# An even layer's attention chain and convolution groups in a new order, and the experts' sums and first item's rows by another way

**Profiler page.** How to read it: one execution, slowest core, us unless ns; L and a number is a source line. 1 busy time by engine, 2 the same in 40 slices (tenths; PEclk the granted TensorE clock), 3 DMA queues, 4 the chain that set the end, 5 groups by cost and what they waited for, 6 DMA issues and landing times.

```text
span 1791.7 us, 24418 instructions
## 1 busy us (share of the span) xinstructions
PE 1697.6 (95%) x9352; PEld 1453.0 (81%) x9352; DVE 1300.9 (73%) x1096; ACT 1050.0 (59%) x916; POOL 125.4 (7%) x107
## 2 busy tenths in 40 slices
PE   5996989999999998979999999999999999999889
PEld 4974989999999987868878878788788788787766
DVE  4865355544964466458888888888888888888997
ACT  4424244434343275437787777777877877878655
POOL 2014000000001000010000000000000000000750
PEclk9997699999998899969999999999999999999999
DMA  7515049855557332739999999999999999999984
GB/s 257 182 61 167 1 154 363 270 177 189 176 189 257 124 104 80 270 123 380 338 375 392 364 366 379 357 382 368 351 396 363 358 391 350 374 375 352 370 302 150
DMA packets 237366, 491.67 MB, mean 274 GB/s; under 512 B 8733, under 2 KB 66337, under 8 KB 237040
## 3 DMA queue, kind: packets, MB, share of 16 engines
q1 hardware_dynamic: 227800, 456.56, 71.2%
q0 software_dynamic: 9504, 34.24, 5.8%
HBM read 463.29 MB, written 27.95 MB: 274 GB/s over the span
## 4 chain that ended last, share of the span: by engine, by line
PE 85%; DVE 7%; ACT 4%; issue 3%; DMA 1%; ACTq 0%; SPq 0%; DVEq 0%
PE bank L668 25%; PE bank L669 24%; PE bank L670 24%; DVE WL L1610 2%; PE bank L979 2%; PE bank L810 1%; PE bank L916 1%; PE bank L1173 1%; DVE WL L1586 1%; ACT WH L1505 1%; DMA ring<-in_w_in_even 1%; PE bank L1137 1%; PE bank L967 1%; ACT WH L1233 1%; ACT L1505 1%
## 5 line engine op out<-in xcount | busy, mean ns | idle before, releaser
L1610 DVE TENSOR_TENSOR WL<-moe_MORE,WH 128x2048 fp32r<-128x2048 f32 x192 | 450.9, 2353 | 85.0 <-ACT WH L1505 83.5
L1505 ACT ACTIVATE WH<-moe_MORE 128x2048 fp32r<-128x2048 f32 x192 | 367.5, 1918 | 165.0 <-PE bank L670 164.9
L1610 DVE TENSOR_TENSOR WL<-ring,WH 128x2048 fp32r<-128x2048 f32 x144 | 338.4, 2355 | 57.5 <-ACT WH L1505 57.4
L668 PE MATMUL bank<-WH,moe_XEH 128*128 128x512 f32 x896 | 361.3, 403 | 9.5 <-DVE WL L1610 6.5
L670 PE MATMUL bank<-WH,moe_XEL 128*128 128x512 f32 x896 | 355.0, 396 | 0.0
L669 PE MATMUL bank<-WL,moe_XEH 128*128 128x512 f32 x896 | 354.9, 396 | 0.0
L1505 ACT ACTIVATE WH<-ring 128x2048 fp32r<-128x2048 f32 x144 | 275.9, 1918 | 95.5 <-PE bank L670 95.5
L668 PE MATMUL bank<-HH,WH 128*128 128x264 f32 x960 | 282.9, 295 | 17.8 <-DVE HL L1604 12.0
L1586 DVE TENSOR_TENSOR WL<-ring,WH 128x2048 fp32r<-128x2048 f32 x80 | 181.1, 2263 | 137.7 <-ACT WH L1233 137.5
L669 PE MATMUL bank<-HL,WH 128*128 128x264 f32 x960 | 277.4, 289 | 0.0
L670 PE MATMUL bank<-HH,WL 128*128 128x264 f32 x960 | 276.8, 288 | 0.0
(11 more groups left out here) (337 smaller groups left out, 1919.6 us busy)
## 6 DMA issues: line engine op xcount, KB each, us to landing
moe_MORE<-in_moe_w_gate SPq DMA_DIRECT2D x72, 1024.0 KB, 6.6
moe_MORE<-in_moe_w_up SPq DMA_DIRECT2D x72, 1024.0 KB, 6.9
ring<-in_moe_w_down SPq DMA_DIRECT2D x64, 1024.0 KB, 6.8
moe_MORE<-in_moe_w_down SPq DMA_DIRECT2D x48, 1024.0 KB, 6.4
ring<-in_moe_w_gate SPq DMA_DIRECT2D x40, 1024.0 KB, 6.0
ring<-in_moe_w_up SPq DMA_DIRECT2D x40, 1024.0 KB, 6.8
ring<-in_w_in_odd SPq DMA_DIRECT2D x24, 1024.0 KB, 5.4
ring<-in_ffn_w_gate SPq DMA_DIRECT2D x11, 1024.0 KB, 8.6
```

Source lines behind the costliest of these rows:

```text
L668: mm(out, lh, rh, start=start, stop=False)
L1505: func(WH[:, q % WRING, :], chunk(q), ACT.Copy).then_inc(s_hi, 1)
L1610: V.tensor_tensor(WL[:, q % WRING, :], chunk(q), full(WH[:, q % WRING, :]), ALU.subtract)\
```

**Timings so far.**

| | us |
|---|---|
| median of 3 runs | 1792.99 (1792.06 to 1793.48) |
| the profiled execution | 1793.41 |
| its span, first to last instruction | 1791.7 |
| TensorE busy | 1697.6 (95%) |
| VectorE busy | 1300.9 (73%) |
| ScalarE busy | 1050.0 (59%) |
| GpSimd busy | 125.4 (7%) |

**Reference program.**

```python
# even layer
a, gate, q, k, v = split(rmsnorm(x) @ w_in)
c = silu(layernorm(causal_depthwise_conv(a * sigmoid(gate), width=31)))
q, k = rmsnorm per head (8 heads of 64)
z = q k^T / 8 + bias                       # samples: against 256 cached positions
log_keep = where(mask, log_sigmoid(-z), 0)
weights = exp(log_sigmoid(z) + suffix_sum(log_keep) - log_keep) * mask
x = x + concat(c, weights @ v) @ w_out
x = x + swiglu(rmsnorm(x))
# odd layer
x = x + retention(rmsnorm(x))
h = rmsnorm(x)
x = x + sum over the 2 best of 8 experts: gate_e * swiglu_e(h)
```

**Modification.** Even layer: TensorE's list has groups 0 and 1 ahead of the spreads, group 2 between `spread_q(3)` and `spread_q(4)`, groups 3, 4 and 5 behind the last query and ahead of the suffix sums, group 6 between suffix sums 3 and 4, and group 7 behind them. The convolution's means come among the heads' sums and behind them, the second ahead of all sample sums. ScalarE makes its first Abs, Exp, Ln pass ahead of the second four logits, with a buffer of its own for each half (LL), and copies the convolution (CA) behind the weights. VectorE's CD comes behind the masks. GpSimd issues the K pages ahead of taps 6 and 7, and 14 of the 16 V pages ahead of its wait for the last group. QS and KQ lie elsewhere.

Experts: OH and its products leave. SP loads the first item's rows too, behind chunk 8 of item 0, once the six writes have landed. OL is turned, and GT copied, ahead of the first item. GpSimd's twelve operations leave; VectorE makes the sums after the last item, in each half of the columns six scalar_tensor_tensor ahead of the three adds.

```diff
-QS = A[0:NS, 2080:2080 + SBW]
-KQ = A[:, 1056:1056 + 2 * SBW].rearrange("p (a b) -> p a b", b=SBW)
+QS = RS[0:NS, :, :].rearrange("p a t -> p (a t)")[:, 0:SBW]
+KQ = A[:, 0:2 * SBW].rearrange("p (a b) -> p a b", b=SBW)
+LL = [L, nc.alloc_sbuf_tensor_at("even_L1", [P, ZP // 2 + ZS], F32, offset=rows_at)]
...
+def av_bank(hp):
+
+    return (5, 6, 7, 1)[hp]
...
+            if isinstance(it, int) and c == X_FIRST:
+                rows_in(0, (s_rows, 16 * 2 * NT))
             if not isinstance(it, int) and c == Y_BACK:
                 rows_out(it - 1, s_yst)
             if c == X_NEXT:
-                if isinstance(it, int):
-                    sp.wait_ge(s_rows, 16 * 2 * NT)
                 rows_in(it + 1, (s_xtp, it + 1))
...
-    for g in range(2 * CGT):
+    for g in range(6):
         spread_taps(g)
     for b in range(4, NS):
         pool.wait_ge(s_kq, b - 3)
         pages(b, cache_k)
+    for g in range(6, 2 * CGT):
+        spread_taps(g)
...
-    pool.wait_ge(s_cg, 2 * CGT)
-    pool.wait_ge(s_ut, 1)
     pool.wait_ge(s_qn, 2 * HP)
-    for b in range(4, NS - 1):
+    for b in range(4, NS - 2):
         pages(b, cache_v)
     for b in range(4):
         pool.wait_ge(s_kq, b + 5)
         pages(b, cache_v)
+    pool.wait_ge(s_cg, 2 * CGT)
+    pool.wait_ge(s_ut, 1)
+    pages(NS - 2, cache_v)
     pool.wait_ge(s_cd, 1)
     pages(NS - 1, cache_v)
...
-    pool.wait_ge(s_xr, 2 * NT)
-    for t in range(NT):
-        rows = slice(0, TOK[t])
-        y0, y1 = YO[rows, t, :], SPARE[t][rows, :]
-        pool.wait_ge(s_gy[t], 32)
-        for c, y in enumerate((y0, y1)):
-            nc.gpsimd.tensor_tensor(y, y, GE[rows, t, 2 + c:3 + c].to_broadcast([TOK[t], D]), ALU.mult)\
-                .then_inc(s_pre, 1)
-        pool.wait_ge(s_pre, 4 * t + 2)
-        nc.gpsimd.tensor_tensor(y0, y0, y1, ALU.add).then_inc(s_pre, 1)
-        pool.wait_ge(s_pre, 4 * t + 3)
-        nc.gpsimd.tensor_tensor(y0, y0, XR[t][rows, :], ALU.add).then_inc(s_pre, 1)
...
+    conv(0)
+    conv(1)
...
         mm(PB[6 + n % 2][:, 0:T], SPREAD[:, n * P:(n + 1) * P], RS[0:2 * H, 1, :],
            start=True, stop=True).then_inc(s_qms, 1)
-        if n % 2:
-            conv(n // 2)
...
-    conv(4)
+    spread_q(3)
+    conv(2)
+    spread_q(4)
     for h in range(4, H):
         scores_even(h)
-    for b in range(3, NS):
-        if b < 6:
-            conv(2 + b)
+    for b in range(5, NS):
         spread_q(b)
-
-    pe.wait_ge(s_conv, 2)
-    for c in range(CT):
-        last = mm(PB[4][:, 0:T], const_("mean_ch"), CA[:, c, :], start=(c == 0), stop=(c == CT - 1))
-    last.then_inc(s_cm, 1)
-
-    for h in range(H + 1):
+    conv(3)
+    conv(4)
+
+    def suffix(h):
...
-    pe.wait_ge(s_la, H - 1)
-    pe.wait_ge(s_cq, 1)
-    for c in range(CT):
-        last = mm(PB[2][:, 0:T], const_("mean_ch"), CQ[:, c, :], start=(c == 0), stop=(c == CT - 1))
-    last.then_inc(s_cm, 1)
-
-    pe.wait_ge(s_kq, NS)
-    for h in range(H):
-        if h % 4 == 0:
-            pe.wait_ge(s_a, h // 4 + 1)
+
+    conv(5)
+    for h in range(4):
+        suffix(h)
+    conv(6)
+    for h in range(4, H + 1):
+        suffix(h)
+    conv(7)
+
+    def attend(h):
+
+        pe.wait_ge(s_a, h // 4 + 1)
         o = HD * (h % 2)
-        out = PB[4 + h // 2][o:o + HD, :]
+        out = PB[av_bank(h // 2)][o:o + HD, :]
         a = A[:, h * ZW:(h + 1) * ZW]
         mm(out[:, 0:SEQ], VT[:, 0, h * HD:(h + 1) * HD], a[:, 0:SEQ], start=True, stop=False)
         mm(out[:, P:SEQ], VT[:, 1, h * HD:(h + 1) * HD], a[:, SEQ:ZW], start=False, stop=True)\
             .then_inc(s_av, 1)
+
+    pe.wait_ge(s_kq, NS)
+    pe.wait_ge(s_la, H + 1)
+    for h in range(4):
+        attend(h)
+    pe.wait_ge(s_conv, 2)
+    for c in range(CT):
+        last = mm(PB[4][:, 0:T], const_("mean_ch"), CA[:, c, :], start=(c == 0), stop=(c == CT - 1))
+    last.then_inc(s_cm, 1)
+    for h in range(4, H):
+        attend(h)
+    for b in range(NS):
+        if b == 2:
+            pe.wait_ge(s_cq, 1)
+            for c in range(CT):
+                last = mm(PB[2][:, 0:T], const_("mean_ch"), CQ[:, c, :], start=(c == 0), stop=(c == CT - 1))
+            last.then_inc(s_cv, 1)
+        if b < 4:
+            pe.wait_ge(s_kv[b], 32 * 3)
...
         if half == 1:
-            last.then_inc(s_lg, 1)
+            last.then_inc(s_lf, 1)
...
-    pe.wait_ge(s_oh, 1)
-    pe.wait_ge(s_hx, 2 * NT)
-    for k in range(DK):
-        for t in range(NT):
-            last = mm(PB[2 if k < 4 else 7][:, (k % 4) * P:(k % 4 + 1) * P],
-                      HX[0:TOK[t], t, k * P:(k + 1) * P], OH[0:TOK[t], t, :],
-                      start=(t == 0), stop=(t == NT - 1))
-    last.then_inc(s_xtp, 1)
...
     def turn_in(it):

-        pe.wait_ge(s_xl, it * 16)
+        pe.wait_ge(s_xl, it * 16 + 16)
         for k in range(DK):
             last = turn(PB[k // 4][:, (k % 4) * P:(k % 4 + 1) * P], XG[:, k * P:(k + 1) * P], ident)
         last.then_inc(s_xtp, 1)

+    pe.wait_ge(s_hx, 2 * NT)
+    pe.wait_ge(s_last, 1)
+    for t in range(NT):
+        last = turn(PB[7][:, t * P:t * P + TOK[t]], OL[0:TOK[t], t, :], ident[0:TOK[t], 0:TOK[t]])
+    last.then_inc(s_turn, 1)
+    turn_in(0)
...
-    pe.wait_ge(s_last, 1)
-    for t in range(NT):
-        last = turn(PB[7][:, t * P:t * P + TOK[t]], OL[0:TOK[t], t, :], ident[0:TOK[t], 0:TOK[t]])
-    last.then_inc(s_turn, 1)
...
-    for h in range(H):
+    def logits(h):
+
         act.wait_ge(s_z, h + 1)
         func(Z[:, h * ZW:(h + 1) * ZW], PB[h % 4][:, 0:ZW], ACT.Identity, bias=bias[:, h:h + 1],
              scale=HD ** -0.5).then_inc(s_zev, 1)

+    def log_keep(g):
+
+        part = slice(g * ZP // 2, ZP // 2 if g == 0 else ZP + ZS)
+        l = LL[g][:, 0:part.stop - part.start]
+        act.wait_ge(s_zev, 4 * (g + 1))
+        if g == 1:
+            act.wait_ge(s_zs, 1)
+        func(l, Z[:, part], ACT.Abs).then_inc(s_ach, 1)
+        act.wait_ge(s_ach, 2 * g + 1)
+        func(l, l, ACT.Exp, scale=-1.0).then_inc(s_ach, 1)
+        act.wait_ge(s_ach, 2 * g + 2)
+        func(l, l, ACT.Ln, bias=1.0).then_inc(s_ln, 1)
+
+    def weights(g):
+
+        part = slice(g * ZP // 2, ZP // 2 if g == 0 else ZP + ZS)
+        act.wait_ge(s_la, 4 if g == 0 else H + 1)
+        func(A[:, part], A[:, part], ACT.Exp).then_inc(s_exp, 1)
+
+    for h in range(4):
+        logits(h)
+    log_keep(0)
+    for h in range(4, H):
+        logits(h)
+    log_keep(1)
+    weights(0)
+    weights(1)
     act.wait_ge(s_cg, 2 * CGT)
     for c in range(2):
         func(CA[:, c, 0:SEQ], PB[4][:, c * SEQ:(c + 1) * SEQ], ACT.Identity,
              bias=param_("conv_b")[:, c:c + 1]).then_inc(s_conv, 1)
...
-    step = 0
-    for g in range(2):
-        part = slice(g * ZP // 2, ZP // 2 if g == 0 else ZP + ZS)
-        act.wait_ge(s_zev, 4 * (g + 1))
-        if g == 1:
-            act.wait_ge(s_zs, 1)
-        for src, f, kw in ((Z, ACT.Abs, {}), (L, ACT.Exp, dict(scale=-1.0)), (L, ACT.Ln, dict(bias=1.0))):
-            if step % 3:
-                act.wait_ge(s_ach, step - step // 3)
-            n = part.stop - part.start
-            if step == 3:
-                act.wait_ge(s_lk, 1)
-            func(L[:, 0:n], src[:, part] if src is Z else L[:, 0:n], f, **kw).then_inc(s_ln if f == ACT.Ln else s_ach, 1)
-            step += 1
     act.wait_ge(s_cd, 1)
     func(CQ, CD, ACT.Square).then_inc(s_cq, 1)
-    for g in range(2):
-        part = slice(g * ZP // 2, ZP // 2 if g == 0 else ZP + ZS)
-        act.wait_ge(s_la, 4 if g == 0 else H + 1)
-        func(A[:, part], A[:, part], ACT.Exp).then_inc(s_exp, 1)
-    act.wait_ge(s_cm, 2)
+    act.wait_ge(s_cv, 1)
     func(RS[:, 0, :], PB[2][:, 0:T], ACT.Sqrt, bias=eps).then_inc(s_crt, 1)
     ln_b = param_("ln_b")
...
-    def copy_in(it, banks=(0, 1)):
+    def copy_in(it):
         act.wait_ge(s_xtp, it + 1)
         for i in range(2):
-            func(XEH[:, 4 * i:4 * i + 4, :], PB[banks[i]][:, :].rearrange("p (k n) -> p k n", n=P), ACT.Copy)\
+            func(XEH[:, 4 * i:4 * i + 4, :], PB[i][:, :].rearrange("p (k n) -> p k n", n=P), ACT.Copy)\
                 .then_inc(s_xeh, 1)

-    copy_in(0, (2, 7))
+    copy_in(0)
...
     for g in range(2):
         part = slice(g * ZP // 2, ZP // 2 if g == 0 else ZP + ZS)
         dve.wait_ge(s_ln, g + 1)
-
-        link(V.scalar_tensor_tensor(out=A[:, part], in0=Z[:, part], scalar=0.0, in1=L[:, 0:part.stop - part.start],
+        dve.wait_ge(s_cg, 3 + g)
+
+        link(V.scalar_tensor_tensor(out=A[:, part], in0=Z[:, part], scalar=0.0, in1=LL[g][:, 0:part.stop - part.start],
                                     op0=ALU.min, op1=ALU.subtract))
-        link(V.scalar_tensor_tensor(out=Z[:, part], in0=Z[:, part], scalar=0.0, in1=L[:, 0:part.stop - part.start],
+        link(V.scalar_tensor_tensor(out=Z[:, part], in0=Z[:, part], scalar=0.0, in1=LL[g][:, 0:part.stop - part.start],
                                     op0=ALU.max, op1=ALU.add))
         mask(Z, g, s_lk)
```

(46 more changed lines are left out.)

17 lines of the change are left out of this document (9 added, 8 removed).

**After the run.** Change in run time: -1.8%.

The changed kernel takes **1762.18 us** (median; 1761.32 to 1763.17), the kernel before beside it 1793.24; the ratio is **0.9819, interval 0.9801 to 0.9837**. Forecast were 1758.5 and a range of 1753 to 1768.

What follows compares the result with a forecast made beforehand. TensorE, back to back in the experts' items, was taken as the bound, so gains lay where it waits or runs slowly. 21.5 + 15.6 - 2.7 + 0.4 = 34.8 less gave 1758.5 us, own range 1753 to 1764, 80% range 1753 to 1768.

Steps and rivals of the forecast that it cites:

- the forecast's walk: Even layer's attention: new order stepped through with old durations, value products starting at 164.5 and not 186.0 us.
- part 1: Even layer's attention chain: reordered groups and passes start the value products 21.5 us earlier, bounds 14 to 24.
- part 3: VectorE's end: twelve added scalar_tensor_tensor, first six hidden, second six not; 2.7 us more, bounds 2.2 and 3.5.
- part 4: First item's rows through DRAM instead of one-hot products: 0.4 us less, bounds 3 less and 6.7 more.
- Part 2: Last item: removing twelve GpSimd operations gives back its whole excess, 15.6 us, bounds 13 and 16.
- the samples: VectorE's attention loop: eight samples at 2.51 us and a 0.29 scaling, 116.4 to 136.8 if none waits.
- the sign of being wrong: Attention stretch: a granted clock of one half between 108 and 160 us would show the forecast wrong.
- The pair at 2.12: Spreads in the earlier trace: a pair at half clock, which the forecast said three idle microseconds after group 0 brought.
- Rival 1: Attention chain only half as much shorter, from TensorE's lower clock or a late page: 7 to 12 us, chance 0.15.
- The check by TensorE's own work: Attention stretch: TensorE's work totals 60 us, so value products start at 160.8 at the earliest, gain at most 25.
- a mean of two landings: First item's row writes: landing taken at 779.5 us, between 778 behind an undisturbed issue and 781.1 as before.
- The estimate of 3.2: Load of the first item's rows: 2.0 us plus bytes over 436 GB/s, making part 4 0.8 us less.

Runs made afterwards that it cites:

- e1_even: The kernel before with only the even layer's edits (group order, LL buffer, value products behind the means): 1776.91 us, ratio 0.9908.
- e2_tail: The kernel before with only the arithmetic on the experts' sums moved from GpSimd to VectorE's end: 1787.12 us, ratio 0.9956.
- e3_rows: The kernel before with only the first item's rows taken through DRAM, the one-hot build and its 24 products gone: 1792.76 us, ratio 0.9981.

**Experiments: what held the attention chain back.**

**Another order for group 2.** Three kernels, each the changed kernel with one edit:

```
 e4_queries:  q3 q4 scores4-7 q5 conv(2) q6 q7 conv(3)
 e5_behind:   q3 q4 scores4-7 q5 q6 q7 conv(2) conv(3)
 e6_split:    q3 c q4 c scores4-7 q5 c q6 c q7 conv(3)     (c: a quarter of conv(2))
```

> The changed kernel with conv group 2 moved behind query 5 and scores 4 to 7 moved ahead of it, nothing else. In the profile after, VectorE waits 4.04 us ahead of sample 4 for query 4, which stands behind that group (6.68 us at the lower clock). Theory A (that wait is on the path): sample 4 without its wait, the sample loop and what follows 3 to 4 us earlier, 3 to 4 us less than the changed kernel, near 0.980 of before. Theory B (the group is only moved: query 6 now waits behind it, or the clock stays low for longer since four queries and eight scores stand in a row without a group): 0 to 1 us less, and the wait turns up ahead of sample 6.

> The changed kernel with conv group 2 behind all eight sample queries. Theory A (the 4 us that VectorE loses in the sample loop are the group standing ahead of a query): no sample waits, the loop lasts 20.4 us and not 24.2, the value products start 4 us earlier relative to the first conv group, about 4 us less than the changed kernel. Rival B (the clock: with no group among the queries TensorE waits 2.5 us per query for VectorE and groups 2 to 5, 14.6 us of work at the full clock, then run in part at the lower one, up to 7 us more): the loop lasts 20.4 but the suffixes start no earlier, 0 to 2 us less.

> The changed kernel with conv group 2 cut into four pieces of four passes (0.9 us each at the full clock, 1.7 at the lower one), one behind each of queries 3 to 6, where VectorE takes 2.5 us per sample. Theory A: no sample waits at either clock, the loop lasts 20.4 us, about 4 us less than the changed kernel. Rival: VectorE's sample loop is not on the path behind it (groups 3 to 5 are), then the loop is 4 us shorter and the value products start where they did, 0 to 1 us less.

Measured: 1765.30 (ratio 0.9824, 0.9800 to 0.9849), 1766.14 (0.9828, 0.9807 to 0.9849) and 1768.67 us (0.9846, 0.9827 to 0.9866); from the first conv group to the value products 69.8, 71.5 and 74.0 us, where the changed kernel has 69.7. None is faster. A row of VectorE's timeline of each, in this order:

```profile
138.16 1.22 DVE L1711 TENSOR_TENSOR even_A<-even_KV,bank 128x1024 f32<-128x1024 f32 x1 [3.90 <-PE bank L848]
```
```profile
143.65 1.76 DVE L1731 SCALAR_TENSOR_TENSOR even_A<-even_Z,even_L 128x1536 f32<-128x1536 f32 x1 [2.19 <-PE bank L806]
```
```profile
136.43 1.22 DVE L1715 TENSOR_TENSOR even_A<-even_KV,bank 128x1024 f32<-128x1024 f32 x1 [3.66 <-PE bank L849]
```

The wait went from sample 4 to sample 6, to the products behind the loop, and to sample 5. Theory A of all three, that the place of group 2 costs 4 us, falls. In e4_queries theory B came out, the wait ahead of sample 6 included. In e5_behind the loop took 20.7 us and nothing behind it came earlier, the outcome of rival B, but not by its reason: TensorE waited nowhere between 116 and 148, and its clock was 0.50 from 124 to 142 all the same. In e6_split the loop itself took 25.0, which neither theory had; pieces of up to 2.08 us, at half clock, stood ahead of the queries. In the changed kernel TensorE is busy for 67.3 of the 69.7 us, so it has no slack in this stretch at half clock, and whatever is put first, something else is late.

**Rows of TensorE (e10_rows128).** The same products and columns, with 128 rows (the cut leaves out that GpSimd writes all rows of SPREAD, that the spreads read all rows of RS, and one memset of RS at the start):

```
-        SPREAD = KO[0:2 * H, 0:2, :]
+        SPREAD = KO[:, 0:2, :]
-                mm(..., C[0:NS, b:b + 1].to_broadcast([NS, P]), QS[:], ...)
+                mm(..., ident[:, b:b + 1].to_broadcast([P, P]), RS[:, :, :]...[:, 0:SBW], ...)
```

> The changed kernel with the eight spreads and the eight sample queries made with all 128 rows of TensorE and not with 16 and 8: the same number of products and columns, ones in one row of the weights and zeros in the others, so that the result is the same; one memset of the roots' tile at the very start. Theory A (the granted clock falls to half at 115 us and stays there for much of 115 to 143 because these products use few rows): the clock stays at full from 100 to 143, TensorE, which is without a gap from 105 to 150, needs 8 to 10 us less, and the value products start 5 to 8 us earlier after the first conv group than the 69.7 to 72.9 so far. Rival B (the rows do not matter to the clock): half-clock time of 17 to 27 us as in all runs so far, value products unchanged.

Its five stretches, beside those of the changed kernel above:

```profile
100.00:115.00 15.00, 12.74 (x59) 9.37 (x58) 11.89 (x21) 2.83 (x6) 3.80 (x3) 1.00 0.30 96
115.00:121.00 6.00, 6.00 (x36) 3.81 (x35) 3.66 (x3) 3.03 (x7) 4.30 (x4) 1.00 0.01 1
121.00:132.00 11.00, 11.00 (x52) 7.75 (x51) 10.71 (x9) 9.63 (x11) 3.58 (x7) 1.00 0.69 191
132.00:143.00 11.00, 8.15 (x38) 6.81 (x36) 10.79 (x8) 3.99 (x3) 4.59 (x4) 1.00 0.00 0
143.00:150.00 7.00, 4.88 (x14) 3.30 (x15) 5.49 (x4) 4.63 (x4) 5.00 (x10) 0.76 0.77 248
```

The clock stays at full to 143; the 0.76 behind that follows 4.97 us in which TensorE waited for VectorE's mask. Conv group 2 takes 3.62 us, no sample waits (eight from 117.25 to 137.31), and TensorE is busy for 60.0 of the 66.6 us to the value products, where it was busy for 67.3 of 69.7. The mechanism of theory A is shown; its size is not: 3.1 us less than in the changed kernel's profile and not 5 to 8. Other work took over, which two rows of VectorE show (0.29 and 1.76 in the changed kernel):

```profile
137.31 1.57 DVE L1717 SCALAR_TENSOR_TENSOR even_Z<-even_Z,R 128x128 f32<-128x128 f32 x1
...
140.59 3.12 DVE L1735 SCALAR_TENSOR_TENSOR even_Z<-even_Z,even_L 128x1536 f32<-128x1536 f32 x1
```

GpSimd builds taps 6 and 7 from 136.85 and 140.30 on, beside these products with two inputs in SBUF. In the median, 1761.44 us, ratio 0.9818 (0.9795 to 0.9840), the gain can't be told from the changed kernel's 0.9819.

**Groups between the spreads (e11_between).**

```
             conv(0)
-            conv(1)
             for n in range(2 * HP):  (spread n)
+                if n in (1, 3): conv(1 + n // 2)
```

> The changed kernel with conv group 1 behind the second spread and group 2 behind the fourth, as the kernel before had them, instead of one ahead of the spreads and one among the queries. In before the clock stayed at full from 115 to 150, with a group behind each two spreads. Theory A (groups between few-row products hold the clock): no half clock until 120, but the samples start 3.6 us later and VectorE's loop of 20.4 us without waits ends where it ends now: value products 0 to 3 us earlier. Rival B (the fall comes whatever the order): samples start 3.6 later and the loop with waits ends 3 to 4 us later, as much lost.

Measured: 1764.14 us, ratio 0.9827 (0.9807 to 0.9846), value products 70.4 after the first group. The clock held to 118 and was at half from 126 to 142, through the queries. A window of its table:

```profile
132.00:143.00 11.00, 11.00 (x29) 6.51 (x28) 10.22 (x10) 5.42 (x7) 1.57 (x3) 0.52 0.36 99
```

Neither theory: the first sample came 20.2 us after the first group (16.8 in the changed kernel), yet only 0.5 waited, and the loop ended 40.9 after it (41.2). The groups put off the fall and did not prevent it.

**The same code, five times.** The changed kernel's even layer is also in e1_even (above) and in e7_sums, e8_read and e9_write (below). From the granted clock of the stretch, half-clock time is twice (1 - clock) times its length:

| profile | clock | half-clock us | to value products us |
|---|---|---|---|
| e9_write | 0.90 | 13.5 | 67.6 |
| e1_even | 0.88 | 16.6 | 69.3 |
| changed | 0.88 | 16.7 | 69.7 |
| e7_sums | 0.86 | 19.9 | 71.0 |
| e8_read | 0.84 | 23.3 | 72.9 |

Same instructions in the same order: 5.3 us between them, and about 0.54 us lost for each microsecond at half clock. So a part of the forecast's miss belongs to each execution and not to the code, and a difference of one or two microseconds between two single profiles of this kernel means nothing unless the clock is read with it.

**Experiments: the tail, and a better kernel.**

**All sums ahead of the adds (e7_sums).** The last three adds of each half in a loop of their own behind both sixes.

> The changed kernel with all twelve products of YO and SPARE ahead of the six adds at VectorE's end. In the profile after the first six are done at 1748.9 and the first add waits 0.43 us for TensorE, later ones 0.26 more. Theory A (VectorE is without a gap from the last low part on, so only these waits go): 0.6 to 0.8 us less at the end. Rival: the output's DMAs of the first half, which now start 3.5 us later, come last, 0 to 2 us more.

Measured: 59.1 us from the last transposes to the end, 60.1 in the changed kernel: 1.0 less. The last row of VectorE:

```profile
1752.32 3.67 DVE L2071 TENSOR_TENSOR moe_YO<-bank,moe_YO 128x512 f32<-128x512 f32 x6
```

Twelve products and six adds run without a gap. From the last add to the end it is 2.4 us, as in the changed kernel (2.5), so the output's DMAs cost nothing more. The ratio, 0.9824 (0.9800 to 0.9849), can't tell so little.

**What GpSimd does beside VectorE (e8_read, e9_write).** Dummy work behind the gathers of the changed kernel:

```
+            for i in range(12): nc.gpsimd.tensor_tensor(G3R, G3R, G3R, ALU.subtract)      (e8)
+            for i in range(36): nc.gpsimd.memset(G3R, 0.0)                                 (e9)
```

> The changed kernel with twelve dummy operations on GpSimd behind the gathers: a tile that nothing uses any more minus itself, 128x1024 floats each, two inputs read from SBUF and none of them bound to the gathers' landing. VectorE keeps the twelve products. Theory A (the removed arithmetic cost 15.6 us because GpSimd's reads and VectorE's low parts with two inputs in SBUF take turns): the low parts beside them take 5 to 6 us and not 2.29, the last item is 12 to 16 us longer than 122.0, 12 to 16 us more than the changed kernel. Rival (what cost was the tile YO or the traffic, not the engine's reading): the last item stays at 122.0, 0 us.

> The changed kernel with 36 dummy memsets on GpSimd behind the gathers, which write a tile that nothing uses any more (128x1024 floats each) and read nothing. Theory A (VectorE's low parts were held up by GpSimd's reads only): VectorE's low parts beside them stay at 2.29 us, the last item at 122.0, nothing lost. Rival B (any GpSimd operation on SBUF takes turns with them): low parts of 3 to 6 us beside the memsets and a last item some 5 to 15 us longer, as with the subtractions, where it was 11.8 longer.

GpSimd's timeline and the low parts beside it (tile WL), first of e8_read, then of e9_write:

```profile
1667.91 44.83 POOL L655 TENSOR_TENSOR SQ<-SQ 128x1024 f32<-128x1024 f32 x12
```
```profile
L1632 DVE TENSOR_TENSOR WL<-moe_MORE,WH x8: 3378/3976/3980, 1672.5 to 1710.9; 128x2048 fp32r<-128x2048 f32 x8
```
```profile
1666.65 36.43 POOL L655 MEMSET SQ<- 128x1024 f32 x36
```
```profile
L1632 DVE TENSOR_TENSOR WL<-moe_MORE,WH x8: 2283/2292/2294, 1666.9 to 1695.3; 128x2048 fp32r<-128x2048 f32 x8
```

With the reads the last item takes 133.8 us (11.8 more; 1775.07 us, ratio 0.9886, 0.9861 to 0.9911), with the writes it takes 122.0 (1763.13 us, ratio 0.9817, 0.9791 to 0.9844). So GpSimd's reads alone, with no gathered tile among them, bring back 11.8 of the 15.6 us, and writes bring back nothing: theory A in its mechanism, in both. Its sizes for e8 were too high, 5 to 6 us for a low part where most took 3.98, and 12 to 16 for the item. The Trainium skill says as much, on the page SBUF — State Buffer, section "Who interferes with whom": a VectorE instruction with two SBUF inputs contends with a GpSimd instruction that reads SBUF, not with one that only writes it. Both runs agree, by 3.98 and 2.29 us.

**Three edits together (e12_all).** e10's rows, e7's sums, and:

```
             conv(5)
+            conv(6)
             for h in range(4): suffix(h)
-            conv(6)
+            conv(7)
             for h in range(4, H + 1): suffix(h)
-            conv(7)
```

> Three edits on the changed kernel: spreads and sample queries with all 128 rows as in e10_rows128, the twelve products of VectorE's end ahead of its six adds as in e7_sums, and conv group 6 moved ahead of the first four suffix products, group 7 between them and the last five. In the trace of e10_rows128 TensorE waits 4.97 us ahead of the suffixes, and group 6 ends at 153.8 where VectorE's second mask is done at 151.5. Theory A (with the clock held, what is left of the stretch is the order of groups 6 and 7): group 6 fills that wait, the last five suffixes start 2.4 us earlier after the first conv group and the heads' sums follow at once, value products 63 to 64 us after the first conv group where e10_rows128 has 66.6 and the changed kernel 69.7; with 1.0 less at the end 4 to 8 us less than the changed kernel, 1754 to 1758. Rival (the clock falls again somewhere in the stretch, or the retention's slow stretches, 31 to 48 us long in the runs so far whatever the kernel, cover it): 65 us or more, and a median within 3 us of the changed kernel's.

Measured: **1757.38 us, ratio 0.9787 (0.9767 to 0.9807)**, the fastest kernel here; the profile's span is 1750.0. The whole stretch from the first conv group to the value products, all at full clock:

```profile
100.00:163.60 63.60, 58.57 (x289) 43.87 (x290) 49.64 (x55) 28.18 (x30) 27.67 (x36) 1.00 0.43 129
```

63.6 us, and the last item's transposes to the end 59.2. That is theory A, but for one step: the last five suffixes start 1.8 us earlier after the first group (49.8 for 51.6) and not 2.4, and TensorE still waits 1.52 ahead of the first suffix. The rest of the 3.0 us comes from group 7, which no longer stands between the suffixes and the heads' sums. That the forecast's walk for the changed kernel also had 63.7 (164.5 less 100.8) confirms nothing, for it had another order. The interval just overlaps that of the changed kernel (0.9801 to 0.9837), so that e12 is faster than that one rests on the trace: 6.1 and 0.9 us, and 4.0 in place of 6.1 even against the shortest profile of the same code, 67.6.

**Why the prediction was right, and where not.**

- **The total and the sign.** 1762.2 in a range of 1753 to 1768. Between the profiles 31.5 us are gone and not 34.8; the 3.3 are 6.1 too much in part 1 and 0.3 in part 3, less 2.2 too little in part 4 and 0.9 that no part claims. Part 2's 15.6 us, nearly half of the sum, came exactly, and with the cause that it gave.
- **Part 1, 15.4 in place of 21.5.** The failed step is the samples: "Eight samples at 2.51 ... end at 136.8 if no sample waits. The queries wait in TensorE's order behind group 2 alone". That group was taken at 3.65 us and ran at 6.68. The walk had the half clock only as a bound, for the spreads ("3.6 us more in all") and the suffixes (7 us), and took full clock for the sum; in the rivals' words, "the new order has no gap above 1.7 us". Against the walk the turns came in time, 12.2 us after the first group (12.5 in the walk), the first sample 1.2 late (16.8 for 15.6), the end of the samples 5.2 late (41.2 for 36.0), and the value products 6.0 late. And the sign of being wrong that the prediction named, a granted clock of one half between 108 and 160, did come: 0.53 from 121 to 132. The runs showed that no gap is needed: the clock fell twice while TensorE was busy without a break, behind products of 8 rows, and once behind products of 16 with pauses of 0.21 us at most, and it did not fall there when the same products had 128. The pair at 2.12 in the earlier trace rows was rightly put down to the idle gap ahead of it, for the clock was already down when it began (0.53 from 107 to 108). But another place of the same trace showed a fall without a gap, and the forecast did not use it:

```profile
148.36 2.84 PE L852 MATMUL bank<-even_A,C 8*128 8x512 f32 x6
151.12 3.63 PE L872 MATMUL bank<-even_CA,C 128*128 128x264 f32 x8
```

Behind three queries in a row and without a gap, the first mean takes 3.63 us, 2.05 at full clock. It is no rule, for three queries in a row from 126.09 on left the clock of before at full, and so did the pairs of spreads between groups (1.15 at 115.31). The new order has the few-row products next to each other. Rival 1 had the right place ("falls to its lower clock in the spreads or suffixes"), with 7 to 12 us; it was 6.1. So the outcome lies between forecast and rival.
- **The check by TensorE's own work** was the better guide and I used it only as a ceiling. I counted 60 us; TensorE was busy for 60.0 in e10_rows128 and 58.6 in e12_all. In the changed kernel it was busy for 67.3 of 69.7 us. In that order TensorE is the bound, and every microsecond at half clock counts at about a half.
- **A second miss in part 1,** hidden under the first. Tap 6 is built only from 146.58 on, beside VectorE's first mask, which takes 2.81 us and not 1.25, and TensorE waits 0.86 for it; the walk had charged the moved taps with nothing. And group 6 stands between suffixes, which in e10 let the last five start 2.3 us after their mask. The order of e12 gave 3.0 us. These two were small here, for nearly all of the 6.0 is there when the samples end.
- **Part 3, 3.0 for 2.7.** Two waits for TensorE, 0.43 and 0.26, were not in the sum. Its hidden half depends on the early gate matrix, as e2_tail showed.
- **Part 4, 2.6 less in place of 0.4 less.** The last write's issue began at 759.30, undisturbed at 0.86 us, since the low part now met the fifth (2.69) and not the last. I had said that the low part "holds another issue" and yet took a mean of two landings, one of them that of the held issue; this is the step that failed. The scatters landed by 761.8, 2.5 us behind the last issue's start, where I took 779.5, 6 behind 773.5. The held fifth issue made that start 1.8 us later after the router's products (21.5 for 19.7), which gives back half of the 3.5. The load took 3.3, and I had 3.6. The estimate of 3.2 that I had from the Trainium skill (DMA: Bandwidth & Descriptors, section "Anatomy of one DMA — SWDGE (gpsimd) path") was within 0.1. That section states its figures for DMAs issued by GpSimd, and this load is issued by SP, so one such agreement doesn't carry them over.
- **Luck.** 2.8 us in the odd layer and 2.2 at the head are not the change's, as e2_tail and e3_rows show; they nearly cancel. The 2.2 us of part 4 that came unforeseen are luck too: with part 4 as forecast the time would have been about 1764.4, still in the range.

What stays open: how much of the half-clock time comes from the spreads and how much from the queries, since e10 changed both (the falls near 122 and 139 stand behind queries alone); when a run of few-row products brings the clock down and when not; and why the odd layer runs at 0.89 to 0.95 of its clock between 440 and 660 us in kernels that share its code. No run here separates these.

**What to carry to other kernels.**

When a reordering leaves an engine without slack, cost it by that engine's own total, at the clock that its products will really get, and not by the chain on another engine. Several products of few rows (16 and 8 here), one behind another, can run TensorE into its lower clock without an idle gap; padding them with zero rows to 128 cost no column and no time here, 1.05 us for a pair of spreads with 128 rows and 1.15 with 16. And cost a moved GpSimd operation by what VectorE does beside it: a low part, with two inputs from SBUF, took 3.98 us beside GpSimd's subtractions and 2.29 beside its memsets.

**Hardware that I had not expected.**

- TensorE fell to its lower clock near 122 and near 139 us without an idle moment ahead, behind 8-row products, and at 115 behind 16-row ones; with 128 rows the clock was 1.00 up to 143 (e10_rows128) and up to the value products (e12_all).
- Few rows are not the only way there: the value products, of 128 rows and two columns, ran at 0.50 in before from 190 to 200 us, with TensorE busy for all 10.00 us.
- Beside a low part on VectorE an indirect DMA's issue on GpSimd took 2.69 us (756.30) where its neighbours took 0.86 to 1.06, and the gathers' issues beside low parts took 2.43 to 2.52 (e9_write), while the low part itself kept its 2.29.
- 36 memsets of 128x1024 on GpSimd, 1.01 us each, cost VectorE nothing; subtractions of the same size, 3.74 us each, took 1.69 us from each low part.
